# The retention's decay matrices of all four heads are made inside the local attention; its masked score tiles take the place of the attention's probabilities

**Trace summary.** One profiled execution on the slowest core, in us unless ns is written; L12 is line 12 of the kernel. 1 busy time (PEld: TensorE's weight loads), 2 busy tenths in 40 slices (PEclk: granted clock), 3 DMA queues, 4 the chain that ended last, 5 costly groups with the idle time before them and its releaser, 6 DMA issues.

```text
span 2256.5 us, 61130 instructions
## 1 busy us (share of the span) xinstructions
PE 2115.8 (94%) x28103; PEld 1427.8 (63%) x28103; DVE 589.5 (26%) x1343; ACT 340.5 (15%) x749; POOL 341.6 (15%) x345
## 2 busy tenths in 40 slices
PE   6998889899999999999789899999999999999997
PEld 3545457647874785466578656666766767675674
DVE  2143553325430441224564500100010100001002
ACT  3104441201000000212542200000000000000001
POOL 1923345000000000193373000000000000000000
PEclk9999999999999999999899799999999999999998
DMA  9222373541322222032000699999889899999994
GB/s 321 85 85 92 120 255 115 189 149 38 111 76 75 75 91 97 1 112 75 1 3 3 246 405 368 395 405 404 303 312 391 327 384 339 386 348 408 405 322 171
DMA packets 173579, 478.75 MB, mean 212 GB/s; under 512 B 11034, under 2 KB 36490, under 8 KB 173194
## 3 DMA queue, kind: packets, MB, share of 16 engines
q1 hardware_dynamic: 170064, 473.95, 56.6%
q10 hardware_dynamic: 3258, 0.86, 0.2%
HBM read 473.74 MB, written 1.05 MB: 210 GB/s over the span
## 4 chain that ended last, share of the span: by engine, by line
PE 74%; DVE 3%; ACT 2%; issue 2%; DMA 1%; DVEq 0%; SPq 0%; ACTq 0%
PE bank L646 72%; PE bank L649 2%; DMA ring<-in_moe_w_dram 1%; ACT ring L1472 1%; ACT hT L1472 0%; DVE small L2019 0%; DVE ring L2183 0%; DVE ring L2277 0%; DVE bank L2015 0%; DVE work L1890 0%; DVE xT L2259 0%; ACT L1472 0%; DVE ring L2177 0%; ACT tmpB L1472 0%; ACT work L1472 0%
## 5 line engine op out<-in xcount | busy, mean ns | idle before, releaser
L646 PE MATMUL bank<-ring,hT 128*32 128x256 f32 (+2 forms) x12032 | 615.8, 353 | 11.7 <-issue 9.5
L646 PEld LDWEIGHTS bank<-ring,hT 128*32 128x32 f32 (+1 forms) x12032 | 405.2, 112 | 213.3 <-issue 24.6
L646 PE MATMUL bank<-hT,ring 128*128 128x256 f32 (+1 forms) x1392 | 438.1, 473 | 10.7 <-issue 3.5
L646 PE MATMUL bank<-ring 64*64 64x64 f32 (+5 forms) x5376 | 353.3, 260 | 41.0 <-ACT ring L1472 16.3
L646 PEld LDWEIGHTS bank<-hT,ring 128*128 128x128 f32 x1392 | 267.6, 194 | 167.5 <-issue 134.4
L646 PEld LDWEIGHTS bank<-ring 64*64 64x64 f32 (+3 forms) x5376 | 296.0, 147 | 92.2 <-issue 64.1
L646 PE MATMUL bank<-ring,gates 128*32 128x256 f32 x5152 | 287.8, 381 | 5.1 <-DMA ring<-in_moe_w_dram 3.2
L646 PEld LDWEIGHTS bank<-ring,gates 128*32 128x32 f32 x5152 | 176.5, 110 | 107.1 <-DMA ring<-in_moe_w_dram 5.2
L1472 ACT ACTIVATE gates<-bank 128x512 f32<-128x512 f32 (+3 forms) x134 | 59.8, 495 | 988.1 <-PE bank L649 580.7
L2568 DVE TENSOR_TENSOR gates<-gates,bank 128x512 f32<-128x512 f32 (+3 forms) x50 | 27.6, 582 | 616.3 <-PE bank L646 616.3
L646 PE MATMUL bank<-work,ring 128*128 128x512 f32 x352 | 151.6, 593 | 1.3 <-issue 0.7
(11 more groups left out here) (219 smaller groups left out, 1224.5 us busy)
## 6 DMA issues: line engine op xcount, KB each, us to landing
ring<-in_moe_w_dram SPq DMA_DIRECT2D x336, 1024.0 KB, 8.0
ring<-in_ada_w_dram SPq DMA_DIRECT2D x24, 2048.0 KB, 8.9
ring<-in_ffn_w_dram SPq DMA_DIRECT2D x23, 1024.0 KB, 7.9
ring<-in_w_in_dram SPq DMA_DIRECT2D x10, 2048.0 KB, 8.2
ring<-in_ffn_w_dram SPq DMA_DIRECT2D x5, 2048.0 KB, 7.7
ring<-in_w_out_dram SPq DMA_DIRECT2D x4, 2048.0 KB, 9.0
ring<-in_w_in_dram SPq DMA_DIRECT2D x2, 1024.0 KB, 16.5
table<-const_table SPq DMA_DIRECT2D x1, 1890.0 KB, 12.7
```

What stands on the lines that cost most here:

```text
L646: return nc.tensor.matmul(o, w, x, start=start, stop=stop)
```

**Timings so far.**

- median of 3 runs: 2259.6 us (2258.42 to 2262.96)
- the profiled execution: 2258.29 us, span 2256.5 us
- busy, share of the span: PE 94%, DVE 26%, ACT 15%, POOL 15%
- chain that ended last: PE 74%, DVE 3%, ACT 2%, issue 2%, DMA 1%
- window and retention of layer 0: about 197 to 296 us of the span
- window and retention of layer 1: about 1060 to 1127 us of the span

**Task.**

```python
def retention_chunkwise(q, k, v, log_gamma, s0):
    ...
    diff = pos[:, None] - pos[None, :]
    intra_decay = jnp.exp(jnp.where(diff[None] >= 0, diff[None] * log_gamma[:, None, None], -jnp.inf))
    scores = jnp.einsum('bnihd,bnjhd->bnhij', qc, kc) * intra_decay
    o_intra = jnp.einsum('bnhij,bnjhe->bnihe', scores, vc)
    k_w = jnp.exp((RET_CHUNK - 1 - pos)[:, None] * log_gamma)
    chunk_kv = jnp.einsum('bnjhd,bnjhe->nbhde', kc * k_w[..., None], vc)
    ...

def window_attention_mixer(p_ctx, p_lat, sink, cos, sin):
    ...
    s_loc = jnp.einsum('bnqgrd,bnkgd->bngrqk', qb, kw).astype(jnp.float32) * scale
    s_ctx = jnp.einsum('bnqgrd,bkgd->bngrqk', qb, kc).astype(jnp.float32) * scale
    ...
    p_l = jax.nn.softmax(jnp.concatenate([s_loc, s_ctx, sink_l], axis=-1), axis=-1).astype(vl.dtype)
```

**Patch.**

- The decays of all four heads are made in the window: VectorE writes a head's arguments at one step, ScalarE takes the three exponentials at the next, VectorE combines them at a later one; every 4 steps in layer 0, every 2 in layer 1.
- The third exponential goes to a part of the buffer `sc` of its own for each parity of heads, no longer to `tmpB`; the decays of heads 2 and 3 lie in `smask`, and the masked score tiles of heads 0 and 1 where the attention's probabilities lay.
- TensorE makes the first retention scores two steps earlier in the window, and the third part there too; VectorE's retention part only masks, head pair by head pair, with the small gate factors after the first pair.
- The copy `ada_rows(0, 1)` moves into the last steps of the window.

```diff
--- before.py
+++ after.py
@@ -276,10 +276,18 @@
         smask2 = arena[:, SLOT + 3072:SLOT + 6144]
 
         def smk(h, part):
-            return grp(smask2 if h // 2 else smask, 3 * (h % 2) + part)
+            return grp(smask2 if h // 2 else arena, 2 * part + h % 2)
 
         def dec(h):
-            return grp(arena if h // 2 else decay, h % 2, 1024)
+            return grp(smask if h // 2 else decay, h % 2, 1024)
+
+        def growth(h):
+            return grp(sc, h % 2)
+
+        def decay_step(l, j):
+
+            every = 4 if l == 0 else 2
+            return divmod(j, every)
 
 
         cin = work[:, 0:3120].rearrange("p (c s n) -> p c s n", c=6, s=2)
@@ -826,10 +834,8 @@
                         ada(1)
                     if 0 <= j - LAG < len(pairs):
                         turn_probs(j - LAG)
-                    if j == len(pairs) + 2:
-                        retention_scores(l, 0, 0)
-                    if j == len(pairs) + 3:
-                        retention_scores(l, 0, 1)
+                    if len(pairs) <= j < len(pairs) + (2 if l else 3):
+                        retention_scores(l, 0, j - len(pairs))
                     if 0 <= j - LAG - 1 < len(pairs):
                         values(j - LAG - 1)
                     if j == len(pairs):
@@ -887,7 +893,6 @@
 
                 if l == 0:
                     ada_turn(0, 1)
-                    retention_scores(0, 0, 2)
                 for part in range(parts):
                     if l == 0:
                         ada(1)
@@ -1599,7 +1604,7 @@
                 m = dec(h)
                 step(fn(m[:, 512:1024], m[:, 512:1024], ACT.Exp))
                 step(fn(m[:, 0:512], const("diff"), ACT.Exp, scale=lgt[:, h:h + 1], bias=l256[:, h:h + 1]))
-                fn(tmpB[:, :], const("diff"), ACT.Exp, scale=ln1[:, h:h + 1], bias=l256[:, 4 + h:5 + h])\
+                fn(growth(h), const("diff"), ACT.Exp, scale=ln1[:, h:h + 1], bias=l256[:, 4 + h:5 + h])\
                     .then_inc(*mark("decays_exp", (l, h)))
 
             def window(l):
@@ -1632,10 +1637,13 @@
                                accum_out=rsm[:, one_col]).then_inc(*read(("sc", l, j, p)))
                         cols = pair_cols(j)
                         fn(es[:, cols], es[:, cols], ACT.Exp).then_inc(*mark("exped", (l, j)))
-                    if j == len(pairs) + 1:
-                        if l == 0:
+                    h, at = decay_step(l, j)
+                    if at == 1 and h < 4:
+                        if (l, h) == (0, 0):
                             act.wait_ge(*when("table_in", "all"))
-                        decays(l, 0)
+                        decays(l, h)
+                    if (l, j) == (0, len(pairs) + 1):
+                        ada_rows(0, 1)
                     if 0 <= j - LAG < len(pairs):
                         turned(j - LAG)
                     done = j - LAG - 2
@@ -1644,13 +1652,9 @@
 
             def retention(l):
                 lo = needed(l)
-                if l == 0:
-                    ada_rows(0, 1)
                 act.wait_ge(*when("gate_sums", l))
                 step(fn(gex, gex, ACT.Exp))
                 fn(kdf, kdf, ACT.Exp).then_inc(*mark("gate_sums_exp", l))
-                for h in range(1, 4):
-                    decays(l, h)
                 for i in range(2):
                     key = ("ro", l, i)
                     act.wait_ge(*full(key))
@@ -1999,6 +2003,21 @@
                     ins.then_inc(*mark("log_decay", l if d else (l, 0)))
                 settle()
 
+            def decay_args(l, h):
+                m = dec(h)
+
+                step(v.tensor_scalar(tmpA[:, :], const("diff"), lsum[:, h:h + 1], 0.0, ALU.mult, ALU.min))
+                settle()
+                v.scalar_tensor_tensor(out=m[:, 512:1024], in0=const("diff"), scalar=ln1[:, h:h + 1],
+                                       in1=tmpA[:, :], op0=ALU.mult, op1=ALU.add)\
+                    .then_inc(*mark("decay_args", (l, h)))
+
+            def decay_sums(l, h):
+                m = dec(h)
+                dve.wait_ge(*when("decays_exp", (l, h)))
+                step(v.tensor_tensor(m[:, 512:1024], m[:, 512:1024], const("diag2"), ALU.mult))
+                step(v.tensor_tensor(m[:, 0:512], m[:, 0:512], growth(h), ALU.add))
+
             def window(l):
                 pairs = window_pairs(l)
 
@@ -2041,18 +2060,15 @@
                         scored(j)
                     if j:
                         normalize(j - 1)
+                    h, at = decay_step(l, j)
+                    if at == 0 and h < 4:
+                        decay_args(l, h)
+                    if l == 0 and at == 2 and h < 4:
+                        decay_sums(l, h)
+                    if l and at == 0 and h:
+                        decay_sums(l, h - 1)
 
             def retention(l):
-                def args(h):
-                    m = dec(h)
-
-                    step(v.tensor_scalar(tmpA[:, :], const("diff"), lsum[:, h:h + 1], 0.0, ALU.mult, ALU.min))
-                    settle()
-                    v.scalar_tensor_tensor(out=m[:, 512:1024], in0=const("diff"), scalar=ln1[:, h:h + 1],
-                                           in1=tmpA[:, :], op0=ALU.mult, op1=ALU.add)\
-                        .then_inc(*mark("decay_args", (l, h)))
-                args(0)
-
                 key = ("gsum", l)
                 dve.wait_ge(*full(key))
                 v.tensor_copy(gex, bank(key)[:, 0:128]).then_inc(*read(key))
@@ -2067,32 +2083,27 @@
                                            in1=dec(h)[:, 0:512] if part == 0 else dec(h)[:, 512:1024],
                                            op0=ALU.mult, op1=ALU.mult).then_inc(*read(key))
 
-                for h in range(4):
-                    m = dec(h)
-                    dve.wait_ge(*when("decays_exp", (l, h)))
-                    step(v.tensor_tensor(m[:, 512:1024], m[:, 512:1024], const("diag2"), ALU.mult))
-                    step(v.tensor_tensor(m[:, 0:512], m[:, 0:512], tmpB[:, :], ALU.add))
+                def gate_factors():
+                    dve.wait_ge(*when("gate_sums_exp", l))
+                    step(v.tensor_tensor(bgf, beta, gex[:, 0:32], ALU.mult))
+                    for p in range(2):
+                        for c in range(2):
+                            hp = slice(p * HD, (p + 1) * HD)
+                            step(v.tensor_copy(
+                                sdec.rearrange("p (g c i) -> p g c i", c=2, i=2)[hp, :, c, :],
+                                gex[:, 64 + 32 * c:96 + 32 * c].rearrange("p (g i q) -> p g i q", i=2, q=2)[hp, :, :, p]))
                     settle()
-                    if h < 3:
-                        args(h + 1)
-                    masked(h, 0)
-                    masked(h, 1)
-                    if l == 0 and h == 1:
-                        ada(0, 1)
-                    if l == 0 and h % 2:
-                        masked(h - 1, 2)
-                        masked(h, 2)
-                    if h == 0:
-                        dve.wait_ge(*when("gate_sums_exp", l))
-                        step(v.tensor_tensor(bgf, beta, gex[:, 0:32], ALU.mult))
-                        for p in range(2):
-                            for c in range(2):
-                                hp = slice(p * HD, (p + 1) * HD)
-                                step(v.tensor_copy(
-                                    sdec.rearrange("p (g c i) -> p g c i", c=2, i=2)[hp, :, c, :],
-                                    gex[:, 64 + 32 * c:96 + 32 * c].rearrange("p (g i q) -> p g i q", i=2, q=2)[hp, :, :, p]))
-                        settle()
-                        v.tensor_copy(mx[:, 1:2], gcs[:, 0:1]).then_inc(*mark("decays", l))
+                    v.tensor_copy(mx[:, 1:2], gcs[:, 0:1]).then_inc(*mark("decays", l))
+
+                settle()
+                for i in range(2):
+                    for part in range(2 if l else 3):
+                        masked(2 * i, part)
+                        masked(2 * i + 1, part)
+                    if i == 0:
+                        if l == 0:
+                            ada(0, 1)
+                        gate_factors()
                 cols = slice(needed(l), TOK)
                 for i in range(2):
                     dve.wait_ge(*when("head_square", ("r", l, i)))
```

**After the run.** New time over old: 0.9971, so close to no change.

| | before | changed |
|---|---|---|
| median of 7 runs | 2261.28 us (2258.42 to 2264.39) | 2255.96 us (2249.25 to 2257.43) |
| ratio to before | | 0.9971, 95% interval 0.9957 to 0.9985 |
| the profiled execution, span | 2256.5 us | 2251.6 us |

What follows compares the result with a forecast made beforehand. The prediction took serial per-head rounds, with TensorE idle, to bound the retention. Layer 1 at -12 + 10 and layer 0 at -8.5 + 6 gave about -4.5 us: 2255 us, with 2246 to 2264 holding it 8 times in 10.

Steps and rivals of the forecast that it cites:

- the rounds bound the retention: Retention behind the attention: serial per-head arguments, exponentials, combining, masking idle TensorE; removing them saves about 12 us (layer 1), 8 to 9 (layer 0).
- the first masks running in the attention's tail: Layer 1: masks of heads 0 and 1 run before the attention ends, leaving TensorE's own work, about 5 us.
- layer 1's attention gives it back: Layer 1's attention window: nearly every added exponential lengthens it, 4 heads x 2.0 to 2.8 us, about 10 us.
- a ring without slack: Layer 1's window: scores, maxima, exponentials, copies and banks wait on each other in a loop; added exponentials cost 2.0 to 2.8 us a head.
- The strongest rival: Both layers' attention: VectorE's work also lengthens it, 4 x 2.6 us each; 28 us lost against 20.5 gained, about 2267 us; slower 0.18.
- The step that was off: Layer 0's attention: idle time takes VectorE's part; ScalarE's counts 1.5 us a head, 6 us in all.

**Why the prediction was right, and which of its terms were off.**

The forecast was 2255 us (2246 to 2264), faster, from a small difference of two large terms: retentions shorter by 12 us (layer 1) and 8.5 us (layer 0), attentions longer by 10 and 6. The kernel took 2255.96 us against 2261.28, ratio 0.9971 (0.9957 to 0.9985), 6.5 us less.

**The main cause.** The gain is layer 0's. There the decays of the four retention heads, made one head at a time behind the attention, had held TensorE up; made inside the attention they cost little. From the maxima of the attention's first step to VectorE's first product behind the retention, layer 0 took 85.1 us instead of 89.9: its retention lost 7.3 us, and its attention grew by only 2.5. In layer 1 the retention lost 10.6 us and the attention grew by 10.8, so nothing is left (59.0 us against 58.8). With layer 1 put back to the old code the kernel was still 0.9968 of the time before (0.9950 to 0.9986); with layer 0 put back, 1.0010 (0.9991 to 1.0028), no measurable gain.

**Luck in the sum.** The forecast had 2.5 us from layer 0 and 2 from layer 1; these stretches gave 4.8 and none. The total of 4.6 us meets the forecast's 4.5 because errors cancel: layer 0's attention cost 3.5 us less than counted, while the two retentions saved 1.2 and 1.4 us less and layer 1's attention cost 0.8 more. The measured 6.5 us have an interval of 3.4 to 9.7, which holds the 4.6; that the two layers add up to the forecast is luck all the same.

**Right: the rounds bound the retention.** The prediction said that each head's chain of arguments, exponentials, combining and masking held the PSUM banks while TensorE stood still. With the decays ready, TensorE's waits of 5.0 and 4.2 us in layer 1 fell to 0.3 us, and in layer 0 it was busy for all of a stretch of 10 us at clock 1.00, where it had been busy for 5.36 at 0.70. Part of this is the clock: layer 1's last 16 products took 3.68 us behind the wait of 4.2 and take 1.95 now. Predicted were 12 and 8 to 9 us, measured 10.6 and 7.3. In layer 0 TensorE now waits 1.5 us there for weights of the conditioning to arrive, which it did not before. The change also moved a copy of the conditioning and the small gate factors; no run took these alone, so their share of layer 0's 7.3 us is open.

**Not needed for it: the earlier scores.** The prediction counted on the first masks running in the attention's tail. With the retention's scores back at their old steps and only the decays early, attention and retention took 84.6 us in layer 0 and 57.7 in layer 1, no more than the 85.1 and 59.0 of the full change. The earlier scores add nothing that these stretches show.

**Right in size, half right in mechanism: layer 1's attention gives it back.** Predicted 10 us, measured 10.8 from the first maxima to the last reciprocal of the softmax sums. The prediction said that each exponential lies in a ring without slack and costs its own 2.0 us or more. The ring is there, but three things add up in it. The exponentials stood ahead of the copies for which TensorE waits: 1.7 and 2.4 us idle at two steps. Behind such a wait TensorE's 20 products took 3.9 and 3.6 us instead of 2.15, and the granted clock of the stretch fell from 0.86 to 0.68. And VectorE's 2.9 us at one step delayed the next scores' mask. With the exponentials left out the attention took 30.4 us, with VectorE's work left out 32.6, against 35.2 with both and 24.4 before: 4.8 and 2.6 us, and 3.4 that go with neither alone. With the same exponentials set behind the two copies it took 30.4 us too, as if they weren't there, the retention behind it 18.8 instead of 23.8, and the kernel 2247.2 us, 0.9939 of the time before (0.9921 to 0.9958). So what the exponentials cost was paid for their place, not for their length. The 6.0 us that then remain in the attention come with VectorE's work.

The Trainium skill, page "TensorE: Matmul & The Clock Gate", section "What's actually happening", says that TensorE has two clocks, 1.2 and 2.4 GHz, that the slow one is the default and that activity releases the fast one. The changed kernel's trace agrees: the two slower groups of 20 come behind waits, and take 1.7 to 1.8 times as long.

GpSimd's part is small. Its normalizing took 1732 ns for one 128x512 tile in layer 1 with VectorE's work beside it, and 1565 ns with that work left out, 2.6 us over 16 tiles. The Trainium skill, page "SBUF — State Buffer", section "SBUF: two separate sides", says that a VectorE operation with two SBUF inputs and a GpSimd operation that reads SBUF exclude each other at a shared pair of ports. These two figures go with it; no run took this cost away by itself.

**The strongest rival: VectorE's work in the ring of both layers.** The prediction put 4 x 2.6 us on it in each layer and 2267 us on the kernel. In layer 0 it falls: everything that was added there cost 2.5 us. In layer 1 it is in part true, with 6.0 us of attention while the exponentials are left out.

**The step that was off: layer 0's attention.** The prediction counted 1.5 us of ScalarE a head, 6 us in all; measured were 2.5 us for all four heads. In 225 to 240 us ScalarE went from 8.90 to 10.93 us busy and VectorE from 8.27 to 10.49, and TensorE stayed at 12.45 to 12.47 with the clock at 1.00. From the first maxima to the third reciprocal it was 7.0 us before and 9.3 changed, and from there to the last 46.6 and 46.8: nearly all of the price was paid at the first steps, and three of the four heads came almost free. Two of every four steps there are on half the keys and the conditioning's products are mixed in; that this is what leaves the idle time is argued, not shown by a run.

**What the difference doesn't say.** Stretches that no edit touches vary from profile to profile: from layer 0's product to layer 1's first maxima 778.4 us before and 778.8 changed, with 780 to 783 in five of the other runs; from layer 1's product to the end of the span it was 1134.7 to 1138.9 us, without the run that had other values in its experts. So single profiles are compared here by the stretches that the change touches, and whole kernels only by the ratio of many runs.

**What to carry to other kernels.**

Work that is moved under another stage is only free where that stage leaves its engine idle at that very step: see in the trace at each step who waits for this engine next, and set the added work behind what frees the others, not ahead of it. In layer 1 ScalarE was busy for 20.6 of 32 us. There the four heads' exponentials, set ahead of the copies of their steps, cost in all about 5 us of attention and 5 more behind it; set behind the copies they cost neither. Start the stretch that is compared ahead of the first added instruction: counted from the first reciprocal, which stands behind the first head's arguments, layer 1 seemed to gain 0.9 us, and it gained nothing. And count what a short wait of TensorE costs afterwards, since the products behind it may run at the low clock.

**What was not expected of the hardware.**

In layer 1 of the changed kernel TensorE's 20 products took 3.6 to 3.9 us instead of 2.15 behind waits of only 1.7 to 2.4 us, and 3.8 to 4.0 us in the run without VectorE's work. In 24 us with three such waits (1066 to 1090 us) the granted clock was 0.68. With the copies first, in the 24 us at the same distance from the first reciprocal, one wait of 2.2 us came and no other above 1 us, and the clock was 0.82:

```profile
1069.00:1093.00 24.00, 18.97 (x145) 12.29 (x144) 19.47 (x53) 17.78 (x47) 20.04 (x13) 0.82 0.01 2
```

The slow products need not stand directly behind the wait. In the kernel before, 16 products behind a wait of 1.8 us ran fast, and the same 16 ran slow 4 us later, without a wait of their own:

```profile
1088.33 1.09 PE L646 MATMUL bank<-ring 128*64 128x128 f32 x16 [1.78 <-ACT ring L1472]
...
1092.77 1.98 PE L646 MATMUL bank<-ring 128*64 128x128 f32 x16
```
